# Two layers of a hybrid diffusion transformer: another order of the attention's steps on TensorE, and a 256-key window for neighbourhood attention

## The diff under test

The loop over pairs puts its parts in another order on TensorE: the mask of pair p, first turns of pair p-2, scores of pair p, (fifth turns), value products of pair p-3, second turns of pair p-2. ScalarE's and VectorE's loops over pairs stay as they are. Latent neighbourhood pairs take 256 local keys in every tile, from windows that begin at multiples of 64 keys; the values are transposed in five blocks for that, one more than before. The gate row is made by eight transposes of a broadcast column in place of two products of a matrix of ones with a diagonal.

```diff
+NAT_KEYS = 2 * P
+NAT_AT = [0, 64, 192, 320, 384]
+NAT_PARTS = [[(0, 0, 128), (192, 128, 64)], [(0, 64, 256)], [(0, 192, 256)], [(0, 320, 128), (192, 448, 64)]]
...
-            return t, kind, h, local_keys(t)[1]
+            return t, kind, h, NAT_KEYS if kind == "n" and t < NLT else local_keys(t)[1]
...
-                    V.tensor_tensor(v3(DIAG[wch], KC), ident.unsqueeze(1).broadcast_to([P, KC, P]),
-                                    gcol[:, 8 * wch:8 * wch + 8].unsqueeze(2).broadcast_to([P, KC, P]), ALU.mult)\
-                        .then_inc(sem("diag"), 1)
...
                     if unit == 1:
-                        for j in range(2):
+                        gla_z(l)
+                        for j in range(3):
                             free(n)
-                            for i in range(4):
-                                t, b = 2 * j + i // 2, i % 2
-                                last = T.transpose(bank(n % 4, P, i * P), FM[:, NQ + b, t * P:(t + 1) * P], ident)
+                            for i in range(4 if j < 2 else 2):
+                                t0, b = NAT_AT[2 * j + i // 2], i % 2
+                                last = T.transpose(bank(n % 4, P, i * P), FM[:, NQ + b, t0:t0 + P], ident)
...
-                    for j in range(2):
-                        T.matmul(place[j], q[j], k[j][:, k0:k0 + nl], start=False, stop=True)
+                    parts = NAT_PARTS[t] if kind == "n" else [(0, k0, nl)]
                     T.matmul(both[:, 0, nl + P:nl + CTX], q[0], k[0][:, LAT + P:TOK], start=True, stop=True).then_inc(sem("even_c1"), 1)
-                    T.matmul(both[:, 1, P:CTX], q[1], k[1][:, LAT:LAT + P], start=True, stop=True)
+                    for at_, key, m in parts:
+                        for j in (1, 0):
+                            T.matmul(place[j][:, at_:at_ + m], q[j], k[j][:, key:key + m], start=False, stop=key == parts[-1][1])
...
                 for p in range(pairs(l) + 3):
                     mods(p)
-                    if in_layer(l, p - 2):
-                        turn_first(p - 2)
                     if 2 <= p <= pairs(l):
                         pe.wait_ge(sem("exp"), 2 * (p - 1) + l * PER["exp"])
                     if l == 0 and p == CTX_PAIRS + 1:
                         pe.wait_ge(sem("mod_out"), 4)
                     if is_lat(l, p):
+                        masked(p)
+                    if in_layer(l, p - 2):
+                        turn_first(p - 2)
+                    if is_lat(l, p):
                         scores_local(p)
                     elif p == pairs(l):
                         turn_gla()
-                    if is_lat(l, p - 2):
-                        turn_second(p - 2)
                     if p < pairs(l):
                         scores_context(p)
-                    if p == pairs(l) + 1:
-                        w_out_first(l, 0, 4)
-                    elif p == pairs(l) + 2:
-                        w_out_first(l, 4, 8)
                     bank7_free(p - 2 + 1)
                     if is_mid(l, p - 2):
                         turn_fifth(p - 2)
                     if p >= 3:
                         products(p - 3)
+                    if is_lat(l, p - 2):
+                        turn_second(p - 2)
+                    if p == pairs(l) + 1:
+                        w_out_first(l, 0, 4)
+                    elif p == pairs(l) + 2:
+                        w_out_first(l, 4, 8)
...
-                    for j in range(2):
-                        last = T.matmul(bank(...), ones[:, :], DIAG[wch][:, j * 512:(j + 1) * 512], start=True, stop=True)
+                    for k in range(KC):
+                        b = (((4, 5), (6, 7)) if half == "a" else ((2, 3), (4, 6)))[wch][k // 4]
+                        last = T.transpose(bank(b, P, k % 4 * P), gcol[:, 8 * wch + k:8 * wch + k + 1].broadcast_to([P, P]), ident)
```

More of the change, by code:

```diff
@@ L107 @@
        "logits": 1, "logit_sub": 1, "logit_exp": 1, "aff": 1, "affT": 1, "picked": 1, "vals": 1, "pickedT": 2, "ptok": 1, "comb": 1 + NLT, "acc": NCT + 1,
-       "proj": 2 * NT + 28, "proj_out": 2 * NT + 28, "scores": NT, "masked": NT, "A": NT, "o": NT, "o_out": NT,
+       "proj": 2 * NT + 29, "proj_out": 2 * NT + 29, "scores": NT, "masked": NT, "A": NT, "o": NT, "o_out": NT,
        "s": UPT * NT // 2, "max": UPT * NT // 2, "exp": UPT * NT, "den": SWA_H * NT // 2, "recip": UPT * NT // 2, "rwide": UPT * NT // 2,
@@ L117 @@
           "h_ctx": (2 * KC, 6, 3, 5),
-          "diag": (2, 2, 1, 1),
+          "gcol": (2, 2, 1, 1),
           "grow": (2, 2, 1, 1),
@@ L175, in bass_hybrid_dit @@
         TM = v3(big[:, NFM * TOK:], NT)
+        NV_LAST = FM[:, AL, 0:2 * P]
         hTv = v3(hT[:, :], KC)
@@ L241, in bass_hybrid_dit @@
         SQUARES, GAIN_X = w(tokens_at, D), w(tokens_at + D, D)
-        DIAG = [w(picked_at + D, D), w(picked_at, D)]
         GROW_F = [w(picked_at + D, D), w(picked_at, D)]
@@ L319, in n_items @@
         def n_items(l, upto):
-            return sum({1: NT + 4, 2: NT}[u] if u in (1, 2) else len(fm_items(l, u)) for u in range(upto))
+            return sum({1: NT + 5, 2: NT}[u] if u in (1, 2) else len(fm_items(l, u)) for u in range(upto))
         def units(l):
@@ L332, in by_column, with values @@
             return ap.rearrange("p (r c) -> p c r", c=GRID_W)
+        def values(kind, h, key, local):
+            if kind == "s":
+                return TM[:, key, TM_SV + (h % 2) * HD:TM_SV + (h % 2 + 1) * HD]
+            if local and key == NLT:
+                return NV_LAST[:, h * HD:(h + 1) * HD]
+            return TM[:, key, TM_NV + h * HD:TM_NV + (h + 1) * HD]
         def local_keys(t):
@@ L374, in key_order @@
             t, kind, h, nl = kind_of(l, p)
-            loc = [local_keys(t)[0] // P + j for j in range(nl // P)]
+            loc = [t, t + 1] if kind == "n" else [local_keys(t)[0] // P + j for j in range(nl // P)]
+            if not nl:
+                loc = []
             return [loc + [NLT, NLT + 1], ([NLT + 1, NLT] + loc) if nl else [NLT, NLT + 1]]
@@ L986, in _ @@
                     n += 1
-                for j in range(2):
+                for j in range(3):
                     act.wait_ge(sem("proj"), n + 1 + l * PER["proj"])
-                    S.activation(TM[:, 2 * j:2 * j + 2, TM_NV:TM_SV], v3(bank(n % 4), 2), ACT.Copy).then_inc(sem("proj_out"), 1)
+                    if j < 2:
+                        S.activation(TM[:, 2 * j:2 * j + 2, TM_NV:TM_SV], v3(bank(n % 4), 2), ACT.Copy).then_inc(sem("proj_out"), 1)
+                    else:
+                        S.activation(NV_LAST, bank(n % 4, 2 * P), ACT.Copy).then_inc(sem("proj_out"), 1)
                     n += 1
@@ L1273, in gate_rows @@
                     g0 = l * PARAMS + P_GAIN + 16 * s + 8
-                    link(V.tensor_tensor(gcol[:, 8 * wch:8 * wch + 8], modv[:, l, 24 * s + 16:24 * s + 24, wch], prm[:, g0:g0 + KC], ALU.mult))
-                    V.tensor_tensor(v3(DIAG[wch], KC), ident.unsqueeze(1).broadcast_to([P, KC, P]),
-                                    gcol[:, 8 * wch:8 * wch + 8].unsqueeze(2).broadcast_to([P, KC, P]), ALU.mult)\
-                        .then_inc(sem("diag"), 1)
+                    V.tensor_tensor(gcol[:, 8 * wch:8 * wch + 8], modv[:, l, 24 * s + 16:24 * s + 24, wch], prm[:, g0:g0 + KC], ALU.mult)\
+                        .then_inc(sem("gcol"), 1)
             def post_att(l):
@@ L1774, in operands, with places, masked @@
                     return [FM[head[j], qb, t * P:(t + 1) * P] for j in range(2)], [FM[head[j], kb, :] for j in range(2)]
-                def scores_local(p):
+                def places(p):
+                    nl = kind_of(l, p)[3]
+                    both = head_scores(p, nl)
+                    return both, [both[:, 0, 0:nl], both[:, 1, CTX:CTX + nl]]
+                def masked(p):
                     t, kind, h, nl = kind_of(l, p)
[L1778 to L1781, removed]
+                    place = places(p)[1]
                     if kind == "n":
@@ L1790, in scores_local @@
                             T.matmul(place[j], ident_lo, band_lo[:, off:off + nl], start=True, stop=False)
-                    for j in range(2):
-                        T.matmul(place[j], q[j], k[j][:, k0:k0 + nl], start=False, stop=True)
+                def scores_local(p):
+                    t, kind, h, nl = kind_of(l, p)
+                    k0 = local_keys(t)[0]
+                    q, k = operands(p)
+                    both, place = places(p)
+                    parts = NAT_PARTS[t] if kind == "n" else [(0, k0, nl)]
                     T.matmul(both[:, 0, nl + P:nl + CTX], q[0], k[0][:, LAT + P:TOK], start=True, stop=True).then_inc(sem("even_c1"), 1)
-                    T.matmul(both[:, 1, P:CTX], q[1], k[1][:, LAT:LAT + P], start=True, stop=True)
+                    for at_, key, m in parts:
+                        for j in (1, 0):
```

(25 more changed lines are left out.)

## The computation

```python
# neighbourhood attention: 4 heads, grid of 8 rows x 64 columns, window of 8 rows x 16 columns
col_start = jnp.clip(cols - NAT_WIN_COLS // 2, 0, GRID_W - NAT_WIN_COLS)
s_loc = jnp.einsum('bchd,brckhd->bhcrk', q_r, k_nb) * scale + bias
s_ctx = jnp.einsum('bchd,bmhd->bhcm', q_r, k_ctx) * scale
p = jax.nn.softmax(jnp.concatenate([s_loc, s_ctx], axis=-1), axis=-1)
out = p_loc @ v_nb + p_ctx @ v_ctx
# sliding window: 8 query heads, 2 key heads, blocks of 128 queries, |key - query| <= 128, and a sink
# around both, in each layer:
x = x + gt_a * rms_norm(mix @ w_out[l], g_post_a)
x = x + gt_f * rms_norm(expert_choice_ffn(h, ...), g_post_f)
```

## Baseline

| what | value |
|---|---|
| time, median of 3 runs | 2014.85 us (2013.0 to 2015.28) |
| profiled execution, its own time | 2012.75 us |
| span of that execution | 2010.9 us |
| TensorE busy (PE) | 1878.4 us (93%) |
| VectorE busy (DVE) | 531.4 us (26%) |
| ScalarE busy (ACT) | 461.5 us (23%) |
| chain that ended last | PE 80%, DMA 12%, DVE 5%, ACT 2% |
| mean granted clock of TensorE | 0.982 of full speed |

### Its profile

The page is one execution under the profiler, slowest core; times in us unless marked ns, Lnnn a source line. Parts: engine busy times, 40 slices in busy tenths (PEclk is TensorE's granted clock), DMA queues, the critical chain, the costliest instruction groups (busy, mean ns, idle before and its releaser), DMA issues.

```text
span 2010.9 us, 28070 instructions
## 1 busy us (share of the span) xinstructions
PE 1878.4 (93%) x12094; PEld 876.8 (44%) x12094; DVE 531.4 (26%) x1192; ACT 461.5 (23%) x959; POOL 158.0 (8%) x225
## 2 busy tenths in 40 slices
PE   5999989999899999999999999999987998888886
PEld 2655646764333333333333565567642332333322
DVE  2020666743420000000002302567433110111113
ACT  4132223433311101110112413134331111110112
POOL 0000021110001111111111000021001000000000
PEclk9999999999899999999999999999998999999998
DMA  9312186011589999999999411130149999999996
GB/s 406 125 42 84 46 360 249 28 64 63 219 341 399 416 402 409 400 415 399 410 410 358 160 49 78 65 130 28 43 160 362 426 426 427 427 426 426 428 428 247
DMA packets 54284, 541.86 MB, mean 269 GB/s; under 512 B 6528, under 2 KB 8704, under 8 KB 23216
## 3 DMA queue, kind: packets, MB, share of 16 engines
q1 hardware_dynamic: 36704, 488.82, 58.6%
q0 software_dynamic: 17344, 51.72, 7.9%
q10 hardware_dynamic: 144, 0.01, 0.0%
HBM read 516.80 MB, written 23.72 MB: 269 GB/s over the span
## 4 chain that ended last, share of the span: by engine, by line
PE 80%; DMA 12%; DVE 5%; ACT 2%; issue 1%; SPq 0%; DVEq 0%; ACTq 0%
PE ps L2071 17%; PE ps L1676 10%; PE ps L2154 9%; PE ps L1906 7%; PE ps L1654 5%; PE ps L2079 5%; DMA ring<-in_wstream 5%; DMA work<-in_wstream 3%; DMA big<-in_wstream 3%; PE ps L1854 3%; PE ps L2161 3%; PE ps L2024 2%; PE ps L1792 2%; PE ps L1827 1%; PE ps L1646 1%; PE ps L1601 1%
## 5 line engine op out<-in xcount | busy, mean ns | idle before, releaser
L2071 PE MATMUL ps<-ring,work 128*32 128x512 f32 (+1 forms) x2560 | 342.6, 596 | 14.3 <-DMA ring<-in_wstream 11.7
L1514 DVE TENSOR_TENSOR work<-glao,ps 128x512 f32<-128x512 f32 x31 | 21.3, 687 | 774.8 <-ACT glao L927 400.9
L1676 PE MATMUL ps<-hT,ring 128*128 128x512 f32 (+1 forms) x592 | 209.6, 513 | 3.5 <-DVE hT L1326 2.1
L2071 PEld LDWEIGHTS ps<-ring,work 128*32 128x32 f32 (+1 forms) x2560 | 103.9, 116 | 244.9 <-issue 229.2
L2154 PE MATMUL ps<-big,work 128*32 128x512 f32 (+1 forms) x1216 | 163.5, 598 | 2.1 <-ACT work L887 2.1
L1676 PEld LDWEIGHTS ps<-hT,ring 128*128 128x128 f32 x592 | 113.1, 192 | 97.9 <-issue 88.1
L1906 PE MATMUL ps<-ring,hT 128*128 128x512 f32 x320 | 138.8, 592 | 0.0
L2079 PE MATMUL ps<-ring,work 128*32 128x512 f32 x1024 | 118.8, 594 | 0.0
L1654 PE MATMUL ps<-ring,hT 128*128 128x384 f32 (+3 forms) x384 | 110.9, 450 | 0.0
L742 ACT ACTIVATE work<-ps,work 128x512 f32<-128x512 f32 (+2 forms) x120 | 81.9, 684 | 83.7 <-DVE work L1210 47.6
L2071 PE MATMUL ps<-big,work 128*64 128x512 f32 x384 | 86.6, 595 | 14.5 <-DMA big<-in_wstream 14.5
(11 more groups left out here) (330 smaller groups left out, 2157.6 us busy)
## 6 DMA issues: line engine op xcount, KB each, us to landing
ring<-in_wstream SPq DMA_DIRECT2D x150, 2048.0 KB, 14.7
big<-in_wstream SPq DMA_DIRECT2D x68, 2048.0 KB, 23.5
hT<-in_wstream SPq DMA_DIRECT2D x12, 1024.0 KB, 31.3
work<-in_wstream SPq DMA_DIRECT2D x12, 1024.0 KB, 34.3
x_kept<-big POOLq DMA_DIRECT2D x14, 512.0 KB, 3.5
big<-x_kept POOLq DMA_DIRECT2D x12, 512.0 KB, 5.5
xn_lat<-big POOLq DMA_DIRECT2D x8, 512.0 KB, 3.8
big<-in_x_all SPq DMA_DIRECT2D x6, 512.0 KB, 6.4
```

The costliest lines, as they stand in the source:

```text
L1676: last = T.matmul(bank(n % 4, tn), uw[:, j * D + kc * P:j * D + kc * P + P], hTv[:, kc, t0:t0 + tn], start=kc == 0, stop=kc == KC - 1)
L2071: last = T.matmul(bank(m)[r:r + block, :], XST[:, kc, e, b:b + block], gate_up[j][kk][:, m * D + h * 512:m * D + (h + 1) * 512], start=kc ...
```

## On the chip

Run time went up by 2.7%.

The kernel with the change took 2067.6 us (median of 4 runs, 2065.18 to 2068.01) beside 2013.92 us for the kernel before (4 runs). The ratio is 1.0274, 95% interval 1.0252 to 1.0295: about 54 us slower. The profiled execution took 2067.43 us, with a span of 2065.6 us, 54.7 us more than the span before.

A forecast was written before the change was run, and what follows sets the result against it. The prediction took TensorE to bound the attention, so waits put on it count in full: 2014.85 + 58 (new wait) - 12 (shorter windows) = 2061 us, 8 times in 10 between 2040 and 2080.

The forecast's parts named there:

- The new wait: Attention on TensorE, second turns to next mask: about 1.3 us of waiting in 22 steps of each layer, 44 in all, +58 us.
- What the shorter windows save: Eight latent neighbourhood pairs falling from 384 to 256 local keys: 1.5 us each in mask, scores, turns and products, -12 us.
- the gate rows, the extra value transposes and the split scores: Cheaper gate rows, extra value transposes and scores split in the edge tiles: put at nothing on balance.
- the sum: Whole kernel: 2014.85 us before, +58 us new wait, -12 us shorter windows, giving 2061 us.
- Prefetch: Weight loading during attention: claimed unable to hide the new wait, since the weight buffers are full then; no separate size.
- The way to the other side: Attention: ScalarE finishes copy and exponential while TensorE's queue drains the products, wait vanishes, about 2002 us; faster given 0.07.

## Review

### Why the prediction was right

**The main cause.** The kernel became 54 us slower because the second turns of a pair (the transposes of its second head's probabilities) now stand last in TensorE's step, directly ahead of the next step's mask, which waits for ScalarE's second exponential of another pair, and ScalarE runs that exponential only after it has copied those second turns. So each step holds a round trip with nothing to fill it: turns end, copy from PSUM, exponential, mask. The trace of the changed kernel shows 58.7 us of such waits in 42 steps. Both ends of the chain were undone by themselves. With the second turns moved back ahead of the context scores, and nothing else changed, the waits fell to 0.7 us and the kernel took 2009.55 us beside 2009.07 us before. With ScalarE's exponential put ahead of its copy, and TensorE's order as changed, they fell to 0.2 us and it took 2018.86 us, beside the same 2009.07 us.

**The new wait: right.** I had read from the trace of the kernel before that second turns, copy and exponential make about 2.0 us from turn to mask, of which 0.66 us is work, and that it falls in 44 steps: +58 us. Measured were 1.40 us at 42 masks, 58.7 us. The other two steps are the last of each layer's loop, which has no mask: there the first turns wait in its place, 1.36 us each (layer 1 at 1482.59, layer 0 at 454.15). So the 44 steps were right, and the wait came to about 61.4 us.

**What the shorter windows save: right in size.** I put it at 12 us, from the rows of the 384-key masks, scores, turns and products. With the whole order and the grouping of the scores put back, so that only windows and gate rows were left of the change, the kernel took 2001.96 us beside 2011.4 us, ratio 0.9952: 9.6 us saved, 6.6 to 12.7. The traces of these two kernels show the windows, with their split scores, apart from the rest, in stretches where both had the full clock. In layer 0, from the first pair's first turns to the last pair's, it is 150.12 us in place of 155.00; in layer 1, from the second pair's, 94.64 in place of 99.53: together 9.8 us, or 1.2 us for each of the eight pairs where I had reckoned 1.5.

I had set the gate rows, the extra value transposes and the split scores at nothing on balance. That is nearly so. The two steps of layer 0 that hold the split scores of the first edge tile kept their length to 0.02 us (3.57 and 4.18 us before, 3.59 and 4.19 with only windows and gate rows changed). TensorE's work on the gate rows fell from 12.7 to 7.6 us in the same two traces, yet half of them are made while TensorE would wait for VectorE's choice of tokens anyway. In layer 1, first before, then with only windows and gate rows changed:

```profile
1511.62 3.62 PE L1900 MATMUL ps<-work,ones 128*128 128x512 f32 x4
1523.33 0.34 PE L1992 MATMUL ps<-cst,work 48*128 48x48 f32 x1 [8.09 <-DVE work L1440]
```

```profile
1502.69 1.92 PE L1927 MATMUL ps<-cst,gcol 128*128 128x128 f32 x8
1514.40 0.34 PE L2019 MATMUL ps<-cst,work 48*128 48x48 f32 x1 [9.80 <-DVE work L1454]
```

The work is 1.70 us shorter and the wait 1.71 us longer. Over both layers that wait grew from 9.5 to 12.1 us, so some 2.5 us of the 5.1 are left, by estimate, less 0.4 us for the value transposes.

**What the sum left out.** It gave +46 us; the ratio gives +54 to +55. The steps also hold a second new wait: the value products, now earlier in the step, wait for VectorE's last product of the pair before, which frees their bank. Products and fifth turns sat idle for 16.3 us in the changed kernel (13.7 + 2.6) and 5.4 us before, 10.9 us more. It stayed at 13.8 us for the products when only ScalarE's order was changed, and fell to 5.8 us when the second turns were put back ahead of the context scores. The prediction did not look at this wait.

Nor did it look at two savings of the new order. The second turns waited 3.2 us in all for VectorE's copy of the first turns before, and 0.4 us after. And the score products are no longer cut by the second turns: in the trace of the changed kernel, without its two pauses, the sliding-window step from 1368.86 to 1374.22 takes 3.69 us (5.36 - 1.36 - 0.31) where the same step took 3.80 us before, by estimate 5 us in 44 steps. Together, 61.4 + 10.9 - 9.8 - 2.8 - 5 makes about 55 us, the time that was measured. That what was left out partly cancels is luck; the mechanism that carries the sum is not.

**Prefetch: right, as far as shown.** I had said that prefetch cannot hide the wait. The attention grew by 27.3 us in layer 0 (from the first pair's turned reciprocals to the last pair's: 279.6 to 468.42 in place of 279.4 to 440.92) and by 24.2 us in layer 1 (from the last product of the linear attention to the last pair's turned reciprocals: 1345.4 to 1495.2 in place of 1318.4 to 1444.0). That is 51.5 of the 54.7 us by which the span grew, so nothing was given back later.

**The way to the other side.** The prediction's rival, in which the wait vanishes and the kernel gets faster, supposed that ScalarE could finish behind the draining products. The copy started 0.04 us after the second turns ended (1374.82 and 1374.86), and not before: it needs them.

### What to carry to other kernels

Before work is moved to the end of a step, follow what waits for it through the other engine's own queue: here the mask did not wait for the second turns at all, but for an instruction that stands behind their copy on ScalarE. A wait at the top of a loop needs enough independent work between it and the last producer on the same engine; here context scores and value products did that, and one call moved was worth 56 us. Products of two heads on separate halves of the partitions should stay paired by size when other work is put between them.

### What was not expected of the hardware

The grouping of products on two halves of the partitions is sensitive to what stands between them: with the same six products, a step took 4.01 us where the second turns cut them into two uneven groups and 3.80 us with even pairs.

The new pauses cost almost no clock. In the kernel after, TensorE was granted its full clock (1.00, 2.4 GHz) from 1360 to 1490, through most of layer 1's attention, though it was busy for only 94.16 of 130 us. After the single pause of 3.37 us ahead of the layer's first mask, which the kernel before has as well (3.4 us), the granted clock was 0.50, the lower level of 1.2 GHz, from 1350 to 1355. The end of layer 0's attention is an exception: from 458 to 461 TensorE was busy for about 1.0 of 3 us, and from 461 to 464 the granted clock was 0.50. In the kernel before it stayed at 1.00 over its last pairs (425 to 445). By estimate that cost under 2 us. The two stretches of layer 1 in the kernel after (span, busy time and rows of PE, PEld, DVE, ACT and POOL, granted clock, DMA share, GB/s):

```profile
1350.00:1355.00 5.00, 5.00 (x23) 3.30 (x21) 1.39 (x2) 0.73 (x2) 3.63 (x2) 0.50 0.00 0
```

```profile
1360.00:1490.00 130.00, 94.16 (x940) 73.63 (x940) 66.36 (x172) 47.10 (x129) 11.89 (x33) 1.00 0.05 13
```
